# Reordering the opening of a fused decoder block: loads, projections, compression and gates

**Trace summary.** How to read it: one execution, slowest core, us unless ns; L and a number is a source line. 1 busy time by engine, 2 the same in 40 slices (tenths; PEclk the granted TensorE clock), 3 DMA queues, 4 the chain that set the end, 5 groups by cost and what they waited for, 6 DMA issues and landing times.

```text
span 1303.3 us, 28377 instructions; the slowest of 8 cores (1290.3 to 1303.3 us)
## 1 busy us (share of the span) xinstructions
PE 1187.4 (91%) x8070; PEld 625.4 (48%) x8070; DVE 691.5 (53%) x1817; ACT 526.7 (40%) x950; POOL 233.2 (18%) x559
## 2 busy tenths in 40 slices
PE   2699999968898999889998999999999998999997
PEld 1345545534455555445555644544544433444443
DVE  1425544366877756576676556775643333334334
ACT  3656610136576455666765502535511111111121
POOL 0001000021221322313134102645500100000000
PEclk9889999989999999999999999999999999999999
DMA  7948165643141411503032245223151996443432
GB/s 158 224 142 210 49 99 116 101 84 73 23 91 23 95 30 25 93 18 79 15 79 33 58 89 110 41 47 74 26 102 37 156 163 238 162 162 133 158 130 97
DMA packets 124017, 125.25 MB, mean 96 GB/s; under 512 B 91872, under 2 KB 113376, under 8 KB 114144
## 3 DMA queue, kind: packets, MB, share of 16 engines
q1 hardware_dynamic: 112880, 86.51, 25.0%
q0 software_dynamic: 10992, 36.93, 16.7%
HBM read 124.55 MB, written 16.91 MB: 109 GB/s over the span
## 4 chain that ended last, share of the span: by engine, by line
PE 68%; DMA 14%; DVE 10%; issue 5%; ACT 2%; SPq 1%; DVEq 1%; ACTq 0%; POOL 0%; POOLq 0%
PE bk L948 24%; PE pvt L1095 16%; PE sc L948 12%; PE pvt L1028 6%; PE sc L1003 5%; DMA U<-kr 5%; DMA QYA<-kr 3%; DMA KV<-x 3%; DMA R<-w_big 1%; PE pvt L973 1%; DVE U L1365 1%; DVE QYA L1385 1%; ACT px L1223 1%; DVE px L1487 1%; PE pvt L1073 1%
## 5 line engine op out<-in xcount | busy, mean ns | idle before, releaser
L948 PE MATMUL bk<-R,HT 128*128 128x512 bf16 (+1 forms) x1952 | 510.6, 368 | 12.5 <-DMA R<-w_big 8.6
L1223 ACT ACTIVATE px<-sc 128x512 bf16<-128x512 f32 (+4 forms) x432 | 220.4, 516 | 151.0 <-PE sc L1003 116.7
L948 PEld LDWEIGHTS bk<-R,HT 128*128 128x128 bf16 x1952 | 181.9, 98 | 154.4 <-issue 35.6
L948 PE MATMUL sc<-R,HT 128*128 128x512 bf16 x864 | 195.9, 383 | 2.3 <-DVE tb L1328 2.3
L1003 PE MATMUL sc<-QYA,KV 128*128 128x512 bf16 (+3 forms) x544 | 178.9, 329 | 3.1 <-ACT px L1223 1.8
L1028 PE MATMUL pvt<-KV,px 128*128 128x129 bf16 x1302 | 141.6, 221 | 37.5 <-DVE px L1487 20.3
L1028 PEld LDWEIGHTS pvt<-KV,px 128*128 128x128 bf16 x1302 | 100.9, 98 | 122.5 <-issue 68.6
L948 PEld LDWEIGHTS sc<-R,HT 128*128 128x128 bf16 x864 | 84.3, 99 | 101.9 <-issue 7.5
L1299 DVE TENSOR_TENSOR kr<-ta,tb 128x512 bf16<-128x512 f32 (+2 forms) x128 | 72.4, 576 | 36.4 <-DVE tb L1295 22.9
L1095 PE MATMUL pvt<-HT,QYA 128*128 128x512 bf16 x384 | 90.7, 379 | 0.0
L1290 DVE TENSOR_TENSOR ta<-bk,rt 128x512 f32<-128x512 f32 (+2 forms) x80 | 44.6, 557 | 66.1 <-PE bk L948 59.6
(11 more groups left out here) (162 smaller groups left out, 1435.3 us busy)
## 6 DMA issues: line engine op xcount, KB each, us to landing
R<-w_big POOLq DMA_DIRECT2D x20, 1024.0 KB, 12.8
KV<-x SPq DMA_DIRECT2D x19, 1024.0 KB, 7.6
R<-x SPq DMA_DIRECT2D x8, 1024.0 KB, 5.7
out<-KV SPq DMA_DIRECT2D x8, 1024.0 KB, 3.9
out<-R SPq DMA_DIRECT2D x7, 1024.0 KB, 3.9
rt<-ropeA SPq DMA_DIRECT2D x64, 96.0 KB, 2.9
HT<-w_out POOLq DMA_DIRECT2D x6, 1024.0 KB, 16.6
QYA<-x SPq DMA_DIRECT2D x5, 1024.0 KB, 7.1
```

What stands on the lines that cost most here:

```text
L948: i = e.matmul(p.BK[b.bank][:, 0:b.w], lhsT=p.HT[:, kc, b.tt * 128:(b.tt + 1) * 128], rhs=w_[:, kc, :], start=(kc == 0), stop=(kc == 15))
L1223: e.activation(out=p.PX[s.f % NPX][0:rows, s.lo:s.hi], in_=p.BK[s.f % 2][0:rows, s.lo:s.hi], func=ACTF.Exp, scale=1.0 / math.sqrt(128.0)). ...
```

**Old kernel.**

| stretch, us | PE busy | DVE busy | ACT busy | granted clock | DMA share | GB/s |
|---|---|---|---|---|---|---|
| 0 to 20 | 1.87 | 3.35 | 9.74 | 1.00 | 0.80 | 162 |
| 20 to 40 | 7.05 | 4.22 | 4.27 | 0.96 | 0.81 | 195 |
| 40 to 60 | 18.25 | 13.70 | 14.15 | 0.87 | 0.92 | 215 |
| 60 to 80 | 14.56 | 9.07 | 13.25 | 0.83 | 0.94 | 281 |
| 80 to 100 | 20.00 | 2.35 | 7.12 | 1.00 | 0.01 | 1 |
| 180 to 210 | 28.20 | 14.32 | 3.53 | 1.00 | 0.92 | 159 |
| 210 to 240 | 30.00 | 10.73 | 2.38 | 1.00 | 0.30 | 58 |
| 240 to 270 | 24.21 | 11.15 | 7.32 | 1.00 | 0.89 | 160 |
| 270 to 300 | 21.76 | 20.79 | 13.08 | 0.83 | 0.21 | 42 |

**Task.**

```python
def reference(x, w_in, cmp_k_w1, ..., w_out, norm_g, final_g):
    h = _rmsnorm(x, norm_g[l])                    # x: 8 x 2048 x 2048, float32
    proj = h @ w_in[l]
    (qa, kca, vca, ksa, vsa, kwa, vwa, za, ga, qb, kb, vb, zb) = jnp.split(proj, offsets, axis=-1)
    qa = _rope(...)                               # 8 heads of 128, 2 key/value heads
    kc = _compress(_rope(kca), cmp_k_pos, cmp_k_w1, cmp_k_w2)   # blocks of 32, stride 16:
    vc = _compress(vca, cmp_v_pos, cmp_v_w1, cmp_v_w2)          #   silu(flat @ w1) @ w2
    o_cmp, p_cmp = _compressed_attention(qa, kc, vc)
    sel_idx = _select_blocks(p_cmp, S)            # top 16 blocks of 64 keys
    o_sel = _selected_attention(qa, _rope(ksa), vsa, sel_idx)
    o_win = _banded_attention(qa, _rope(kwa), vwa, 512)
    gates = jax.nn.sigmoid(ga)
    o_a = gates[..., 0:1] * o_cmp + gates[..., 1:2] * o_sel + gates[..., 2:3] * o_win
    y_a = o_a * jax.nn.silu(za)
    o_b = _banded_attention(_rope(qb), _rope(kb), vb, 128, sink=sinks)   # 16 heads of 64
    y_b = o_b * jax.nn.silu(zb)
    x = x + jnp.concatenate([y_a, y_b], axis=-1) @ w_out[l]
    return _rmsnorm(x, final_g)
```

**Patch.** The ORDER of the opening is new, with the waits of the loads that belong to it. Weights w0 and the x tiles 0 to 2 are issued at once; x3 waits for w0, w1 waits for x5, x6 waits for w1. KC_KS_KW and VC_VS_VW are done for the row tiles 0 to 5 first, then the tiles 6 to 15 with one VC_VS_VW tile after every second KC_KS_KW tile and five at the end. The squares of a tile follow the matmuls and evictions of a projection tile in each engine's order. w2 waits for the last x tile. The compression moves from the QA0 tiles 10, 11 and 13 to 1, 6 and 8, and w4 is loaded before w3. The gates are finished in three groups of row tiles instead of one.

```diff
--- before.py
+++ after.py
@@ -439,47 +439,68 @@
 MASKED = [max(s.mm for s in ASTEP if s.u.k == k) for k in range(2)]
 
 
+FIRST = 6
+RG_AT = {9: (0, 8), 13: (8, 13)}
+RG_LAST = (13, NT)
+
+
 def plan_order():
     o = Order()
-    for nm in ("w0", "w1"):
-        o.add("load", nm)
-    o.add("xs", 0)
-    o.add("xm", 0)
-    o.add("prep", 0)
-    o.add("xs", 1)
-    o.add("xm", 1)
-    o.add("prep", 1)
+    o.add("load", "w0")
+    for t in range(2):
+        o.add("xs", t)
+        o.add("xm", t)
+        o.add("prep", t)
     o.add("xs", 2)
-    for t in range(NT):
-        if t + 2 < NT:
-            o.add("xm", t + 2)
+    o.add("xm", 2)
+    o.add("load", "w1")
+
+    def rows(t, last):
+
+        if t <= last:
+            o.add("prep", t)
+        if t + 1 <= last:
+            o.add("xs", t + 1)
+            o.add("xm", t + 1)
+
+    for t in range(FIRST):
         o.dense(KC_KS_KW, t)
-        if t + 3 < NT:
-            o.add("xs", t + 3)
-        if t == 5:
-            for tt in range(6):
-                o.dense(VC_VS_VW, tt)
-        elif t > 5:
-            o.dense(VC_VS_VW, t)
-        if t == 6:
-            o.add("load", "w2")
-            o.add("load", "ga")
-        if t + 2 < NT:
-            o.add("prep", t + 2)
+        rows(t + 2, FIRST - 1)
+    for t in range(FIRST):
+        if t == 3:
+            o.add("xs", FIRST)
+            o.add("xm", FIRST)
+        o.dense(VC_VS_VW, t)
+        if t == 3:
+            rows(FIRST, NT - 1)
+    rows(FIRST + 1, NT - 1)
+    o.add("load", "w2")
+    o.add("load", "ga")
+    tv = FIRST
+    for t in range(FIRST, NT):
+        o.dense(KC_KS_KW, t)
+        rows(t + 2, NT - 1)
+        if t % 2:
+            o.dense(VC_VS_VW, tv)
+            tv += 1
     o.add("load", "w1k")
+    for t in range(tv, NT):
+        o.dense(VC_VS_VW, t)
     o.add("load", "w1v")
     for t in range(NT):
         o.dense(QA0, t)
         o.dense(GATES, t)
-        if t == 10:
+        if t == 1:
             o.add("hid", 0)
             o.add("load", "w4")
-        if t == 11:
+        if t == 6:
             o.add("hid", 1)
             o.add("load", "w3")
-        if t == 13:
+        if t == 8:
             o.add("cout", 0)
             o.add("cout", 1)
+        if t in RG_AT:
+            o.add("rg", *RG_AT[t])
     merge(o, "attn_a", ASTEP, [(0, begins(0, 0) - 1, [(QA1, t) for t in range(NT)], {}),
                                (begins(0, 0), K1_STEP - 1, [(K1_V1, t) for t in range(NT)],
                                 {1: [("load", "w_za0")]}),
@@ -730,13 +751,11 @@
     e.dma_start(out=p.IDENT[:], in_=p.ident_d).then_inc(p.d_c1, 16)
     e.dma_start(out=p.GCOL[:], in_=p.gcol_d).then_inc(p.d_c1, 16)
     e.dma_start(out=p.XIN[0], in_=xv[0]).then_inc(p.d_x[0], 16)
+    e.wait_ge(p.d_x[0], 16)
     e.dma_start(out=p.XIN[1], in_=xv[1]).then_inc(p.d_x[1], 16)
     e.wait_ge(p.d_x[1], 16)
-    rope_table(0)
-
-    e.wait_ge(p.d_w[R0], 32)
     e.dma_start(out=p.XIN[2], in_=xv[2]).then_inc(p.d_x[2], 16)
-    for r in range(1, NRT):
+    for r in range(NRT):
         rope_table(r)
     ns = 0
     for it in ORDER.items:
@@ -744,6 +763,10 @@
             t = it[1] + 3
             if t < NT:
                 e.wait_ge(p.act_hb, t - 2)
+                if t == 3:
+                    e.wait_ge(p.d_w[R0], 32)
+                if t == FIRST:
+                    e.wait_ge(p.d_w[R1], 32)
                 e.dma_start(out=p.XIN[t % 3], in_=xv[t]).then_inc(p.d_x[t % 3], 16)
             if t == 9:
                 e.dma_start(out=p.ESINK[:], in_=p.sinks_d).then_inc(p.d_c2, 16)
@@ -850,15 +873,14 @@
         else:
             bid = LOADS[nm]
             if nm in ("w3", "w4"):
-                e.wait_ge(p.pe_hid, 2 if nm == "w3" else 4)
+                e.wait_ge(p.pe_hid, 4 if nm == "w3" else 2)
             elif nm == "w2":
-                e.wait_ge(p.pe_pm, blk_of(KC_KS_KW, 6).n + 1)
+                e.wait_ge(p.d_x[(NT - 1) % 3], 16 * ((NT - 1) // 3 + 1))
             elif nm == "w0":
-
-                e.wait_ge(p.d_x[0], 16)
+                pass
             elif nm == "w1":
 
-                e.wait_ge(p.d_x[1], 32)
+                e.wait_ge(p.d_x[(FIRST - 1) % 3], 16 * ((FIRST - 1) // 3 + 1))
             else:
                 before = {ZA0: QA1, QB0: ZA0, QB1: KB_VB, ZA1: QB0, ZB0: QB1, ZB1: ZA1}[bid]
                 e.wait_ge(p.pe_pm, blk_of(before, NT - 1).n + 1)
@@ -1274,6 +1296,7 @@
     nf = 0
     ns = 0
     nu = 0
+    ng = 0
 
     def rope(b, c0, nh, d, outs, copies=()):
 
@@ -1335,6 +1358,21 @@
                                    in0=p.TB.rearrange("p (c d) -> p c d", c=4), scalar=0.5, in1=o, op0=ALU.mult,
                                    op1=ALU.mult).then_inc(p.dve_kr, 1)
             n_kr += 1
+
+    def gates(a, b):
+
+        nonlocal ng
+        g, rg = p.GATES[:, a:b, :], p.RGATES[:, a:b, :]
+        e.wait_ge(p.act_pm, blk_of(GATES, b - 1).ra)
+        e.tensor_scalar(out=g, in0=g, scalar1=0.5, scalar2=0.5, op0=ALU.mult, op1=ALU.add).then_inc(p.dve_gate, 1)
+        e.wait_ge(p.dve_gate, ng + 1)
+        if ng == 0:
+            e.wait_ge(p.pe_hid, 4)
+        e.tensor_scalar(out=rg, in0=g, scalar1=TINY, scalar2=None, op0=ALU.max).then_inc(p.dve_gate, 1)
+        e.wait_ge(p.dve_gate, ng + 2)
+        e.reciprocal(out=rg, in_=rg).then_inc(p.dve_gate, 1)
+        ng += 3
+        e.wait_ge(p.dve_gate, ng)
 
     def finish_a(u):
 
@@ -1457,16 +1495,9 @@
                               ).then_inc(p.dve_bias, 1)
         elif kind == "attn_a":
 
-            e.wait_ge(p.act_pm, blk_of(GATES, NT - 1).ra)
-            e.tensor_scalar(out=p.GATES[:], in0=p.GATES[:], scalar1=0.5, scalar2=0.5, op0=ALU.mult, op1=ALU.add
-                            ).then_inc(p.dve_gate, 1)
-            e.wait_ge(p.dve_gate, 1)
-            e.wait_ge(p.pe_hid, 4)
-            e.tensor_scalar(out=p.RGATES, in0=p.GATES[:], scalar1=TINY, scalar2=None, op0=ALU.max
-                            ).then_inc(p.dve_gate, 1)
-            e.wait_ge(p.dve_gate, 2)
-            e.reciprocal(out=p.RGATES, in_=p.RGATES).then_inc(p.dve_gate, 1)
-            e.wait_ge(p.dve_gate, 3)
+            gates(*RG_LAST)
+        elif kind == "rg":
+            gates(it[1], it[2])
         elif kind == "attn_b":
             e.wait_ge(p.act_sink, 1)
         if kind == "v" and it[1].last:
```

**Outcome.** The kernel now needs 0.76% more time.

The kernel after took 1313.31 us in the median (1312.51 to 1314.87, four runs) against 1303.68 us before (four runs): a ratio of 1.0076, with a 95% interval of 1.0059 to 1.0094. It is slower by about 9.6 us, where I had forecast 22 us less. The profiled execution took 1312.51 us; its slowest core is 7, with a span of 1311.5 us. All times and ratios here are of fast executions; in some others the cores of one die show a lower granted clock and take longer, and those are left out.

The account below looks back on a forecast made before the run. After about 68 us TensorE was taken as the bound, so gains come from starting that stretch earlier and removing waits where the attention begins: 1303.6 - 15 - 9 + 2 = 1281.6 us; predicted 1281.5, range 1271 to 1292.

Parts of the forecast that it names:

- From there [68 us] until the attention it [TensorE] never is [short of data]: From about 68 us to the attention: TensorE never lacks data, so time is won only by starting that stretch earlier.
- About 15 us gained in the opening: Opening: block 0 and three tiles land together near 28 us; second projection starts near 59 instead of 75, about 15 us gained.
- About 9 us gained where the attention begins: Start of the attention: early compression, loads landing long before and a reciprocal in three parts remove TensorE waits, about 9 us.
- Three bursts of loads cost 2 us: QA0 projection: loads in three separate bursts can each hold a turned tile some 20 us; 2 us net charged.
- The strongest other side: QA0 bursts stop TensorE about 7 us each, shared start delays the first projection: about 1308 us; chance of slower 0.04.

**Why the prediction was wrong.**

I forecast 1281.5 us (1271 to 1292); the kernel takes 1313.3.

**The main cause.** In the new order VectorE takes the reciprocal that the next row tile's scaling needs only after it has moved the tile before it from PSUM to HT, and those moves stand behind the rope of a K tile. With one V projection tile to two K tiles, one K tile of 3.45 us is all the TensorE work that hides this round: rope, moves, reciprocal, scaling on ScalarE (2.0 us), transposes. TensorE waits 12.4 us in six pieces between 84 and 190 us. A late reciprocal stands before four of them (8.5 us), and three of these are followed by sixteen matmuls at 5.13 us instead of 3.62, with a granted clock of 0.50 for some 3 us. With that one reciprocal of 0.15 us put back in front of the moves, and nothing else changed, the kernel took 1298.0 us instead of 1313.3, a ratio of 0.9967 to the kernel before instead of 1.0076.

- **"From there [68 us] until the attention it [TensorE] never is [short of data]": this step failed.** I read TensorE's unbroken work after 68 us as a property of the work. It was one of the order: before, the reciprocal stood ahead of the moves, and each row tile that was prepared beside the second projection had a K and a V tile as cover. The sum on the slowest cores: the second projection starts 7.1 us earlier, one more row tile has still to be transposed (0.9), 12.4 us of waits, 5.1 us of low clock (three times 1.51 for the matmuls and 0.2 for the transposes) and about 1.0 us for transposes that start behind a wait (six times 1.05 instead of 0.89). That gives 12.3 us later, and QA0 starts at 189.2 instead of 176.8.
- **"About 15 us gained in the opening": mis-sized, 7.1 us (5.0 in the mean of the cores).** I let the first weight block and three row tiles move together and land near 28 us. (From there six tiles of 4.5 us and about 3 us of low clock end at 58, and not at the 56 that I wrote; the second weight block, due at 57 to 59, covers the difference.) The code does not do that: it issues tile 1 only when tile 0 has landed. Tile 0 took 15.17 us beside the weights, instead of the 7.56 it took with only tile 1 beside it, and tile 1 then 8.25, so it landed at 25.48. The weights were there by about 23 us, but TensorE's order has the transposes of tile 1 ahead of the first projection, which started at 32.28 us; in the kernel before it was 28.44. Among the first six tiles TensorE waited 2.67 and 2.34 us for scaled tiles, with 5.30 us for the matmuls behind each wait. With the first weights held until tile 0 has landed and tile 1 issued beside tile 0, as before, the kernel took 1309.89 us: under 3 us less, with overlapping intervals.
- **"About 9 us gained where the attention begins": near.** TensorE's waits of 2.48 us for weights and 6.95 us for VectorE became 1.46 (now for VectorE) and 0.35, which is 7.6 us less. With the early compression, the earlier loads and the gates in groups undone, the kernel took 1320.75 us, 8 us more than with them.
- **"Three bursts of loads cost 2 us": not seen.** From 180 to 240 us TensorE is busy without a break, and on the slowest core the longest transfer of a turned tile in the QA0 projection took 12.6 us from issue to landing, where 20.30 and 22.15 us were seen before.
- **The strongest other side named the wrong danger for this order.** It gave 1308 us by three stalls of the transfers that turn a tile. The time came out on that side, but by the waits for scaled tiles.

The opening as changed is no gain even without the misplaced reciprocal: QA0 then starts at 176.0 us in the mean of the cores, against 173.6 before, because 8.3 us of waits remain on every core behind the start of the second projection, 5.9 for the moves themselves and 2.4 for a scaled tile. The attention then starts at 257.7 us, against 257.0 before, so the whole gain of 1298.0 us over the kernel before arises behind that point. A V tile after every K tile, with the reciprocal left where it is, also takes most of the waits away (3.9 us are left of 12.4); that kernel took 1305.6 us, as its compression and a QA0 tile then wait 3.9 and 6.5 us. So the loss needs both the late reciprocal and the thin cover.

VectorE started a reciprocal at 117.39 us whose input was there at 115.99. The Trainium skill, "PSUM — Partial Sum Buffer", section "Engine vs sequencer instructions", states that the queues of ScalarE, VectorE and GpSimd are strictly first in, first out; by that rule the trace agrees, with 1.4 us lost on a 0.15 us instruction.

Tile 0 took 15.17 us beside the weights. The Trainium skill, "DMA: Bandwidth & Descriptors", section "Issuing engines are not separate DMA queues", states that transfers started by different engines interleave on the same sixteen DMA engines; by that rule the trace agrees, as the tile's time about doubled from 7.56 us.

Of the 11.7 us by which QA0 starts earlier with the reciprocal ahead (mean of the cores), 4.2 are won before the second projection, 4.1 are shorter waits behind its start, and the remaining 3.5 are put down to the clock: on the slowest cores three groups of slow matmuls became one, which accounts for 3.4. Behind the start of the attention another 4 us came with the same edit, and their cause stays open.

**What to carry to other kernels.**

Before reordering, write out for one turn of a loop the chain from engine to engine that prepares the next tile, in each engine's own order, and compare it with the work that covers it; a stage that never waited may only have had cover. Keep a tiny instruction that another engine waits for in front of long ones that themselves wait. When transfers are started together, the one that is needed first may land later, so look at it by itself. Read each queue's waits line by line before you count transfers as moving together: here one added wait put three tiles in a row.

**What the runs showed of the hardware.**

- Waits of TensorE of 2.3 to 2.7 us were mostly followed by a clock at the lower of its two levels, 1.2 GHz: the granted clock was 0.50 from 121 to 124 us, behind a wait of 2.52 us, and 0.99 in the next 2 us. Sixteen matmuls took 5.13 to 5.30 us there instead of 3.62. A wait of 2.40 us was followed by 3.62 in the kernel after and by 5.30 in the one with the reciprocal ahead, and one of 2.79 us, with the first transfers as before, by 3.62. Waits of 1.24 and 1.60 us in the kernel with the reciprocal ahead were followed by 3.62. So a wait of 2.5 us cost about 4.2 us here, where the clock fell.
- A row tile issued beside a weight block took 15.17 us instead of 7.56, and the DMA engines moved no more for it: 150 GB/s in the first 20 us against 162 before.
